# The second FFN product by Strassen's scheme in an fp32 encoder layer: seven half products with the weights moving

## What was changed

Of the 44 contraction tiles of the second product, 40 now go through seven half products too; the first 4 stay as plain units behind them (the tail, `hid_t`, 4 units, one for each 512 columns).

The 40 tiles are 10 x 4. A pair of tiles, the two halves of the tokens and two blocks of 512 output columns form one 2 x 2 block product. A group `n` takes four such pairs (8 tiles, `OUT_K` = 4 operand slices) and two of the four column blocks, so there are 5 x 2 = 10 groups: its weights are four pieces (a11, a12, a21, a22) of two parts `i`, each 128 x 1024, laid out on the host in the order of use (`w_ffn_pieces`). A group has 7 products of two steps; a step is 12 matmuls (2 slices x 2 token tiles x 3) of 512 columns, with the hidden operand stationary and the weights moving (`out_step`). The seven hidden-side operands per pair of tiles (the four blocks and their sums and differences, high and low) are made once, in the first product, and kept in DRAM (`xop_dram`, 20 x 7 x 256 KB stored; read back in five loads of 1 MB for each of seven operands).

In the first product DVE writes gate x up into `h_even` or `h_odd` (pairs in turn) and no longer makes a low part; for every two pairs GpSimd makes the sums and the low parts (`operands`), ACT the high parts (`high_in_place`) and the stores (`store_operands`, `store_sums`). In the second product the products are summed in PSUM in three chains of two banks. ACT copies the first product's banks to another chain (`first_kept`); DVE reads banks after a product (`read_out`, 12 reads of 128 x 512 per group) into `acc`, makes six sums of weight pieces per group (`out_sum`) and 14 low parts (`step_low`); GpSimd makes two more sums per group (a11 + a12). SP loads pieces of group n+2 and, every second group, the operands of the next four pairs of tiles. The signs of half of the output are turned in the last addition. `acc` lies where `act_lo` was; `gain_ffn` is moved.

The diff, cut to its core:

```diff
+OUT_PAIRS = (FT - CH) // 2
+OUT_K = 4
+OUT_GROUPS = 2 * OUT_PAIRS // OUT_K
+STEPS = 2 * PRODUCTS
...
+CHAINS = (((2, 3), (4, 5), (6, 7)), ((0, 1), (4, 5), (2, 3)), ((6, 7), (4, 5), (0, 1)))
+CHAIN_OF = (0, 1, 2, 0, 2, 1, 2)
+EVICTED = ((1, 1, 1), (2, 1, 0), (3, 0, 0), (4, 1, 1), (5, 1, 0), (6, 0, 1))
+READS = 2 * len(EVICTED)
+SUMS = 6
+SUM_STEP = {8: (1, 0), 9: (2, 0), 10: (1, 1), 11: (3, 0), 12: (2, 1), 13: (3, 1)}
...
+    def fetch_pieces(n):
+        for kind, i in ((2, 0), (3, 0), (0, 0), (2, 1), (3, 1), (0, 1), (1, 0), (1, 1)):
+            fetch_piece(n, kind, i)
+    def fetch_operand(c, j):
+        if c:
+            sp.wait_ge(op_done, OPS_OUT + STEPS * (2 * c - 1) + 2 * j + 2)
+        for which in range(2):
+            sp.wait_ge(h_stored[which], 16 * (which + 1) * OUT_K * (c + 1))
+        sp.dma_start(xop[j][:].rearrange("p k a t -> p k (a t)").bitcast(F32),
+                     xop_dram.ap()[OUT_K * c:OUT_K * c + OUT_K, OPERAND[j]].rearrange("k p a -> p k a")).then_inc(
+                         xop_landed[j // 2], 16)
...
+    for n in range(OUT_GROUPS):
+        reload = n % 2 and n < OUT_GROUPS - 1
+        if reload:
+            for j in range(4):
+                fetch_operand((n + 1) // 2, j)
...
+        sp.wait_ge(lo_ready, LO_OUT + STEPS * n + (STEPS - 1 + 3))
+        if n == 0:
+            sp.wait_ge(h_stored[1], 32 * OUT_PAIRS)
+        if n + 2 < OUT_GROUPS:
+            fetch_pieces(n + 2)
+        if reload:
+            for j in range(4, PRODUCTS):
+                fetch_operand((n + 1) // 2, j)
...
+    def take(tile, i, x, y):
+        nc.gpsimd.tensor_tensor(value(tile, i), x, y, ALU.subtract).then_inc(h_summed, 1)
+    def low_in_place(tile, parts):
+        nc.gpsimd.tensor_tensor(tile[:, parts, 1], tile[:, parts, 1].bitcast(F32), tile[:, parts, 0].bitcast(F32),
+                                ALU.subtract).then_inc(h_lo_ready, 1)
+    def operands(i, first=False):
+        pool.wait_ge(hid_ready, i * 2 + (CH + 1))
+        if first:
+            for slot in range(2):
+                pool.wait_ge(hid_stored[slot], 16 * (CH // 2))
+        else:
+            pool.wait_ge(h_stored[1], i * 32)
+        take(h_sums, 0, value(h_even, 0), value(h_even, 1))
+        take(h_sums, 3, value(h_even, 1), value(h_even, 0))
+        pool.wait_ge(h_summed, i * SUMS + 2)
+        pool.wait_ge(h_hi_ready, i * 3 + 1)
+        low_in_place(h_even, slice(0, 1))
+        pool.wait_ge(hid_ready, i * 2 + (CH + 2))
+        take(h_sums, 1, value(h_sums, 3), value(h_odd, 1))
+        take(h_sums, 2, value(h_odd, 1), value(h_even, 1))
+        pool.wait_ge(h_summed, i * SUMS + 4)
+        take(h_even, 1, value(h_odd, 1), value(h_odd, 0))
+        pool.wait_ge(h_summed, i * SUMS + 5)
+        nc.gpsimd.tensor_tensor(value(h_sums, 3), value(h_even, 1), value(h_sums, 0), ALU.add).then_inc(h_summed, 1)
+        pool.wait_ge(h_hi_ready, i * 3 + 2)
+        low_in_place(h_odd, slice(0, 2))
+        pool.wait_ge(h_summed, i * SUMS + SUMS)
+        pool.wait_ge(h_hi_ready, i * 3 + 3)
+        low_in_place(h_sums, slice(0, 4))
+    operands(0, first=True)
+    with pool.Fori(1, OUT_PAIRS) as i:
+        operands(i)
+    for n in range(OUT_GROUPS):
+        a11, a12, _, _ = out_raw(n)
+        for i in range(2):
+            pool.wait_ge(w_summed, SUMS_OUT + SUMS * n + SUM_COUNT[3, i])
+            pool.wait_ge(lo_ready, LO_OUT + STEPS * n + (2 + i + 3))
+            pool.wait_ge(a12_landed[n % 2], FOUR_OUT + 32 * (n // 2) + 32)
+            nc.gpsimd.tensor_tensor(w_raw[:, i], a11[i], a12[i], ALU.add).then_inc(out_four, 1)
...
+                if j == 2 and q % 2 == 0 and before:
+                    act.wait_ge(h_summed, r * (2 * SUMS) + (q // 2) * SUMS)
+                    high_in_place(h_sums, slice(0, 4))
+                if j == 4 and q % 2 == 0 and before:
+                    store_sums(r, q // 2, r * 2 + (q // 2 - 1))
+                if j == 3 and q % 2:
+                    act.wait_ge(h_lo_ready, r * 6 + (1 + 3 * (q // 2)))
+                    store_operands(r * 2 + q // 2, h_even, 1, 0, 0)
...
-            act.wait_ge(hid_stored[q % 2], p0 * 8 + (32 + 16 * (q // 2)))
-            nc.scalar.copy(hid_st[:, q % 2, 0], gu[:].rearrange("p a t -> p (a t)")).then_inc(hid_hi_ready, 1)
+            if q % 2 == 0:
+                high_in_place(h_even, slice(0, 1))
+            else:
+                high_in_place(h_odd, slice(0, 2))
...
+    for v in range(STEPS * OUT_GROUPS):
+        n, u = divmod(v, STEPS)
+        act.wait_ge(op_done, OPS_OUT + v + 1)
+        if u == 1:
+            (a, _), _, (b, _) = CHAINS[n % 3]
+            if n:
+                act.wait_ge(out_read, READS * (n - 1) + 6)
+            else:
+                act.wait_ge(combined, OPS_OUT)
+            nc.scalar.copy(bank[:, b:b + 2], bank[:, a:a + 2]).then_inc(first_kept, 1)
+        if v + 4 < STEPS * OUT_GROUPS:
+            step_high(v + 4)
+        else:
+            m, half = divmod(v + 4 - STEPS * OUT_GROUPS, 2)
+            split_hi(N_TAIL + m, (N_TAIL + m) % 2, half)
+        if v == 2:
+            act.wait_ge(h_summed, SUMS * OUT_PAIRS)
+            high_in_place(h_sums, slice(0, 4))
+        if v == 4:
+            store_sums(OUT_PAIRS // 2, 0, OUT_PAIRS - 1)
...
+    def out_sum(n, which, i):
+        a11, _, a21, a22 = (pieces[i] for pieces in out_raw(n))
+        if which == 1:
+            dve.wait_ge(lo_ready, LO_OUT + STEPS * (n - 1) + (10 + i + 3) if n else LO_OUT - 2 + i + 3)
+            dve.wait_ge(three_landed[n % 2][i], FOUR_OUT + 48 * (n // 2) + 48)
+            dst, x, y = w_raw[:, i], a21, a22
+        elif which == 2:
+            dve.wait_ge(three_landed[n % 2][i], FOUR_OUT + 48 * (n // 2) + 48)
+            dst, x, y = a21, a21, a11
+        else:
+            dve.wait_ge(lo_ready, LO_OUT + STEPS * n + (i + 3))
+            dve.wait_ge(w_summed, SUMS_OUT + SUMS * n + SUM_COUNT[2, i])
+            dst, x, y = a11, w_raw[:, i], a11
+        nc.vector.tensor_tensor(dst, x, y, ALU.add).then_inc(w_summed, 1)
+    def read_out(n, idx):
+        j, th, half = EVICTED[idx // 2]
+        t, fb = 2 * th + idx % 2, 2 * half + n % 2
+        src = bank[:, CHAINS[n % 3][CHAIN_OF[j]][idx % 2]]
+        dve.wait_ge(op_done, OPS_OUT + STEPS * n + 2 * j + 2)
+        if READS * n + idx > 5:
+            dve.wait_ge(out_read, READS * n + idx - 5)
+        if n < 2 and j in (1, 2, 3, 6):
+            ins = nc.vector.tensor_copy(acc[:, fb, t], src)
+        else:
+            ins = nc.vector.tensor_tensor(acc[:, fb, t], acc[:, fb, t], src, ALU.add)
+        ins.then_inc(out_read, 1)
...
+                    dst = (h_even, h_odd)[q % 2]
+                    if not (first and q < 2):
+                        dve.wait_ge(h_stored[q % 2], p0 * (8 + 8 * (q % 2)) + 16 * (1 + q % 2) * (q // 2))
+                        if q % 2 == 0:
+                            dve.wait_ge(h_summed, p0 * (SUMS // 2) + SUMS * (q // 2))
+                    nc.vector.scalar_tensor_tensor(dst[:, :, 1].bitcast(F32), up[:], -1.0, gu[:], ALU.mult,
                                                    ALU.mult).then_inc(hid_ready, 1)
...
-                if j == 1 and not (first and q == 0):
-                    dve.wait_ge(hid_hi_ready, f)
-                    nc.vector.tensor_tensor(hid_st[:, (q + 1) % 2, 1], gu[:].rearrange("p a t -> p (a t)"),
-                                            hid_st[:, (q + 1) % 2, 0].bitcast(F32),
-                                            ALU.subtract).then_inc(hid_lo_ready, 1)
...
+    for v in range(STEPS * OUT_GROUPS):
+        n, u = divmod(v, STEPS)
+        if u >= 3:
+            read_out(n, u - 3)
+        elif u == 0 and n:
+            read_out(n - 1, READS - 1)
+        if v + 4 < STEPS * OUT_GROUPS:
+            step_low(v + 4)
+        else:
+            m, half = divmod(v + 4 - STEPS * OUT_GROUPS, 2)
+            split_lo(N_TAIL + m, (N_TAIL + m) % 2, half)
+        if u in SUM_STEP and n + 1 < OUT_GROUPS:
+            out_sum(n + 1, *SUM_STEP[u])
+    read_out(OUT_GROUPS - 1, READS - 1)
...
+    def out_step(n, j, i):
+        v = STEPS * n + 2 * j + i
+        pe.wait_ge(lo_ready, LO_OUT + v + 3)
+        slot = (LO_OUT + v) % 4
+        banks = CHAINS[n % 3][CHAIN_OF[j]]
+        high, low = (w[:, slot].rearrange("p s c -> p (s c)") for w in (w_hi, w_lo))
+        for kk in range(2):
+            cols = slice(kk * T, (kk + 1) * T)
+            for tt in range(2):
+                hi, lo = (xop[j][:, 2 * i + kk, part, tt * P:(tt + 1) * P] for part in range(2))
+                out = bank[:, banks[tt]]
+                nc.tensor.matmul(out, hi, high[:, cols], start=j < 2 and i == 0 and kk == 0, stop=False,
+                                 skip_group_check=True)
+                nc.tensor.matmul(out, hi, low[:, cols], start=False, stop=False, skip_group_check=True)
+                last = nc.tensor.matmul(out, lo, high[:, cols], start=False, stop=i == 1 and kk == 1,
```

(26 more changed lines are left out.)

325 lines of the change are left out of this document (190 added, 135 removed).

## The computation

```python
gu = rmsnorm(h, g_pre_ffn) @ w_ffn_in          # (512, 2048) @ (2048, 2*5632)
g, u = jnp.split(gu, 2, axis=-1)
h = h + rmsnorm((jax.nn.silu(g) * u) @ w_ffn_out, g_post_ffn)   # (512, 5632) @ (5632, 2048)
```

## Baseline

| | |
|---|---|
| time, median of 3 runs | 2779.7 us (2779.51 to 2779.93) |
| profiled execution: its own time, its span | 2780.32 us, 2778.5 us |
| TensorE (PE) busy, 16596 matmuls | 2746.9 us (99%) |
| VectorE (DVE) busy | 1667.4 us (60%) |
| ScalarE (ACT) busy | 999.8 us (36%) |
| GpSimd (POOL) busy, 25 instructions | 18.2 us (1%) |
| granted TensorE clock | 0.998 of full speed |

### Its profile

How to read it: one execution, slowest core, us unless ns; L and a number is a source line. 1 busy time by engine, 2 the same in 40 slices (tenths; PEclk the granted TensorE clock), 3 DMA queues, 4 the chain that set the end, 5 groups by cost and what they waited for, 6 DMA issues and landing times.

```text
span 2778.5 us, 41235 instructions
## 1 busy us (share of the span) xinstructions
PE 2746.9 (99%) x16596; PEld 2461.2 (89%) x16596; DVE 1667.4 (60%) x2097; ACT 999.8 (36%) x1323; POOL 18.2 (1%) x25
## 2 busy tenths in 40 slices
PE   8999999999999999999999999999999999999997
PEld 7999888888888888879999999999998888888886
DVE  7888555555554432386888888888883232224534
ACT  7333333333334322353444444444442111213422
POOL 0000000000000000000000000000000000000000
PEclk9999999999999999999999999999999999999999
DMA  6433422222235444254333333433337253443322
GB/s 252 152 114 135 141 76 87 80 76 82 84 103 158 141 142 145 91 190 160 122 132 134 117 147 113 151 113 143 122 116 286 91 184 105 150 166 114 134 94 106
DMA packets 158154, 364.68 MB, mean 131 GB/s; under 512 B 17126, under 2 KB 51294, under 8 KB 155486
## 3 DMA queue, kind: packets, MB, share of 16 engines
q1 hardware_dynamic: 146160, 325.26, 34.3%
q10 hardware_dynamic: 11886, 37.87, 3.5%
HBM read 321.08 MB, written 42.00 MB: 131 GB/s over the span
## 4 chain that ended last, share of the span: by engine, by line
PE 87%; issue 10%; ACT 1%; DVE 1%; DMA 1%; SPq 0%; POOL 0%; DVEq 0%; POOLq 0%
PE bank L2191 10%; PE bank L2193 10%; PE bank L2192 10%; PE bank L2113 10%; PE bank L2112 10%; PE bank L2111 10%; PE bank L1952 8%; PE bank L1953 8%; PE bank L1954 8%; PE bank L1985 1%; DMA x_f<-xT 0%; DVE resid_b L1649 0%; PE bank L2260 0%; ACT x_f L766 0%; PE bank L1998 0%
## 5 line engine op out<-in xcount | busy, mean ns | idle before, releaser
L731 ACT CAST w_hi<-w_raw 128x1024 fp32r<-128x1024 f32 x290 | 292.0, 1049 | 938.4 <-PE bank L2193 527.1
L1184 DVE TENSOR_TENSOR w_lo<-w_raw,w_hi 128x1024 fp32r<-128x1024 f32 x288 | 341.1, 1222 | 456.3 <-ACT w_hi L731 456.3
L2111 PE MATMUL bank<-act_hi,w_hi 128*128 128x256 f32 x1664 | 471.4, 283 | 2.4 <-DVE act_lo L1275 1.4
L2112 PE MATMUL bank<-act_lo,w_hi 128*128 128x256 f32 x1664 | 471.2, 283 | 0.0
L2113 PE MATMUL bank<-act_hi,w_lo 128*128 128x256 f32 x1664 | 471.2, 283 | 0.0
L2111 PEld LDWEIGHTS bank<-act_hi,w_hi 128*128 128x128 f32 x1664 | 319.6, 192 | 2.9 <-DVE act_lo L1275 1.6
L2112 PEld LDWEIGHTS bank<-act_lo,w_hi 128*128 128x128 f32 x1664 | 319.7, 192 | 0.1
L2113 PEld LDWEIGHTS bank<-act_hi,w_lo 128*128 128x128 f32 x1664 | 319.7, 192 | 0.0
L1952 PE MATMUL bank<-act_hi,w_hi 128*128 128x512 f32 x752 | 296.4, 394 | 1.4 <-DVE w_lo L1184 1.4
L1953 PE MATMUL bank<-act_lo,w_hi 128*128 128x512 f32 x752 | 293.2, 390 | 0.0
L1954 PE MATMUL bank<-act_hi,w_lo 128*128 128x512 f32 x752 | 293.1, 390 | 0.0
(11 more groups left out here) (261 smaller groups left out, 5396.0 us busy)
## 6 DMA issues: line engine op xcount, KB each, us to landing
w_raw<-w_in SPq DMA_DIRECT2D x92, 512.0 KB, 4.2
w_raw<-w_ffn_out SPq DMA_DIRECT2D x88, 512.0 KB, 4.4
w_a_even<-w_ffn_in SPq DMA_DIRECT2D x80, 512.0 KB, 5.3
w_a_odd<-w_ffn_in SPq DMA_DIRECT2D x60, 512.0 KB, 4.4
hid_dram<-hid_st ACTq DMA_DIRECT2D x44, 512.0 KB, 5.1
w_raw<-w_ffn_in SPq DMA_DIRECT2D x36, 512.0 KB, 5.1
w_raw<-w_out SPq DMA_DIRECT2D x32, 512.0 KB, 4.4
w_raw<-w_ple_gate SPq DMA_DIRECT2D x32, 512.0 KB, 4.1
```

Source lines behind the costliest of these rows:

```text
L731: nc.scalar.copy(w_hi[:, 2 * par + half], w_raw[:, half]).then_inc(hi_ready, 1)
L1184: nc.vector.tensor_tensor(w_lo[:, 2 * par + half], w_raw[:, half], w_hi[:, 2 * par + half].bitcast(F32), ALU.subtract).then_inc(lo_ready, 1)
L2111: nc.tensor.matmul(out, w_hi[:, slot, k], hi, start=k == 0, stop=False)
L2112: nc.tensor.matmul(out, w_hi[:, slot, k], lo, start=False, stop=False)
```

## On the chip

The kernel now needs 1.7% less time.

The changed kernel takes 2732.1 us (median of 4 runs, 2731.3 to 2732.7) beside 2779.8 for the kernel before (2779.5 to 2779.9): ratio 0.9828, 95% interval 0.9811 to 0.9846. The forecast was 2728, own range 2725 to 2733. The profiled execution took 2732.7, span 2730.9.

A forecast was written before the change was run, and what follows sets the result against it. TensorE bound it, 99% busy, without idle time in the second product. 2780.3 - 53.9 + 2 (seam and far end, +1 each) = 2728.4 us profiled, 2728 at the median; own range 2725 to 2733, whole range 2725 to 2760.

The forecast's parts named there:

- The removal, -53.9: Second product on TensorE: 2112 matmuls become 1874; 238 fewer at 0.2265 us each save 53.9 us.
- Rival 4: Second product: matmuls do not fall as said or their interval grows, chains alternating between two banks; 25 us, 2753; chance 0.03.
- GpSimd, 9.2 us a round: First product: GpSimd's nine new instructions per two pairs take 9.2 us, between 4.8 and 17.4.
- The conflict, half of it beside the combines, 0: First product: if VectorE and GpSimd exclude each other on SBUF, VectorE needs 39.7 of TensorE's 40.3 us; cost 0, bad end 48.
- The forecast's edge for VectorE: First product, half beside combines: VectorE becomes the bound at 9.8 us of GpSimd a round; each us above costs 20.
- Rival 1: First product: VectorE slightly late, by conflict or handovers, 0.3 to 1.5 us x 20; 2734 to 2758; chance 0.17.
- Rival 2: First product: slow GpSimd instructions make VectorE or GpSimd the bound; 104 us at 15 a round, 152 at most; chance 0.11.
- Second product steady, 0: Second product's groups: VectorE needs at most 35.3 of 38.05 us, closest margin 1.1; cost 0, bad end 2 us x 10.
- The seam, +1: Change from first to second product: loads of operands and the second a12 piece may land late; +1 us, bounds 0 and 6.
- The far end, +1: End of the second product: first tail weights are held back and land about 7 us later; +1 us, bounds 0 and 6.

The follow-up runs named there:

- experiment 4: Changed kernel with GpSimd's two sums of the second product's first group cut from 1024 to 8 elements each (result wrong): 2729.3 us.
- experiment 5: Changed kernel with four more GpSimd additions of 512 elements in each of the 20 rounds of the first product: 2762.4 us.
- experiment 7: Changed kernel with each of GpSimd's two sums per group of the second product done twice: 2749.6 us.
- experiment 9: Changed kernel with two more GpSimd additions of 512 elements in each of the 20 rounds of the first product: 2738.1 us.
- experiment 1: Changed kernel with operands 4 and 5 sent behind the second a12 piece of group 0, not ahead of it: 2729.1 us.
- experiment 8: Changed kernel with only operand 0 sent early, operands 4 and 5 behind the second a12 piece, one first-group sum a product later: 2726.4 us.
- experiment 2: Changed kernel with operands 0 and 1 sent ahead of the last weight pieces and the wait before them: 2728.6 us.
- experiment 3: Changed kernel with the load orders of experiment 1 and experiment 2 together: 2728.6 us.

## Looking back

### Why the prediction was right, and what it had wrong

- **The removal, -53.9.** Right: 238 matmuls, 390 ns shown as before, and nothing between them. Rival 4 is out: alternating chains cost nothing.
- **GpSimd, 9.2 us a round.** Right in size (9.0 alone), by a way that could have failed: the slope of a memset times three. The estimate from the Trainium skill's figure (GPSIMD Engine Reference, Performance versus the Vector engine) gave 8.2; the measured slope is (2.50 - 0.74)/768 = 2.29 ns an element, with 0.15 us fixed.
- **The conflict, half of it beside the combines, 0.** The exclusion is there, as experiments 4, 5, 7 and 9 show by taking some of GpSimd's reads away or adding some, and the size was a little better than forecast: VectorE 38.28 in two pairs, forecast 39.7. From 33.5 without the conflict (an inference: 34.68 less the 1.2 of the low parts) that is 4.8 for 9.0 us of GpSimd: half is beside something, and not only beside combines, since 0.54 of an addition's 0.74 holds VectorE. The forecast's edge for VectorE, 9.8 us of GpSimd a round with one us lost for each above it, was too early and too steep: at 9.0 + 2 x 1.3 = 11.6 the cost is 0.16 us a round (1.8 by the forecast), at 14.2 it is 1.4 (4.4). Rivals 1 and 2 are real mechanisms with their edge further off than priced.
- **Second product steady, 0.** Right (304.00 of 304). VectorE needs 34.0 of 38.05 a group (forecast 35.3 at worst).
- **The seam, +1: the step that was mis-sized.** Measured 2.0 + 2.6 + 1.7 = 6.3, just over the upper bound of 6. The working had the right places (operand 1, the a12 piece) and the wrong times of landing: it let transfers land one after another at 0.4 MB/us with nothing else moving, while by the bytes 0.85 to 0.9 MB of loads sent behind and a store of 0.26 MB moved as well; that is 2.8 to 2.9 of the 3.3 and 3.6 us. The row of 12.5 us for 2 MB stood for the bound of 6 and was not used for the landings. For the piece it then compared its landing with ScalarE's slack of 5.7, and left out that VectorE behind it is held up by GpSimd, step after step. Nor did it have the third term, the clock that a gap costs.
- **The far end, +1.** It is 0: no wait of TensorE stands there.

So the forecast of 2728.4 for the profiled execution is 4.3 short: the seam 5.3 too low, the far end 1 too high. The median lies 0.9 us inside the upper end of the forecast's own range, and 1 of the 2 us that the sum allowed was for a term that wasn't there, so that it lies inside is in part luck. Experiments 1, 4 and 8 attribute it: each takes away what it names, and the time goes with it. What decides whether the clock falls after a gap of 2 us stays open. Two readings of the prediction are off without effect: VectorE's share in the first product was 86% (34.68 of 40.32), not 84, and its twos and threes stand in six slices, not seven.

### What to carry to other kernels

Work given to an idle GpSimd that reads SBUF is not free for VectorE: price each such instruction as a turn of VectorE's (here 0.54 us for 256 elements, 1.5 to 1.8 for 1024) and check it against VectorE's idle time in one period, then once more at each change of stage, where VectorE has a backlog to work off. Where many large loads are in flight, take a transfer's landing from the nearest row of a crowded stretch, not from bytes ahead of it over the rate. Moving a load forward in a full queue moves another back: see which one. But look for a hole in the queue first, as a load that is moved into it (experiments 2, 3 and 8) brings all behind it forward. And see what a semaphore that counts two transfers makes wait.
